# Meta rows of the four latent key and value chunks from raw fp32 tiles

### What does this kernel compute?

```python
hn = _rmsnorm(concatenate([meta, x]), attn_norm_w)     # 16 meta rows ahead of 512 token rows
proj = hn @ w_in                                       # a_q, a_k, a_v, a_g, b_cq, b_ckv, b_kr, b_g
...
qB  = _rmsnorm(b_cq, mla_q_norm_w) @ w_uq              # 512 latent columns
kvB = _rmsnorm(b_ckv, mla_kv_norm_w) @ w_ukv           # 256 latent columns -> 2048 columns
k_nope, vB = kvB[..., :128], kvB[..., 128:]
...
h = h + concatenate([oA, oB]) @ w_out
```

### What does the change do?

The meta rows of chunks 22 to 25 come from unsplit fp32 rows (`ckvm_full`) against the raw tiles. One group of four matmuls for each chunk, two tiles by two halves of 256 columns, each into its own 32 partitions of the bank, stands ahead of the last token block of the chunk's second tile. ScalarE and VectorE add the two tiles' parts in halves. The raw slots of these chunks are given back when TensorE has finished the last tile in them. The split tokens `metaT`, which no matmul read any more, go with their copy, fill and difference; the tile `meta_full` takes their space, so that addresses stay.

```diff
-SIGNED_AT, META_UNITS, FULL_UNITS = 16, 4 * KC + 2, 41
+SIGNED_AT, META_UNITS, FULL_UNITS = 16, 107, 41
...
-        metaT = sb("metaT", [P, META_UNITS, META], F32R)
-        meta_full = sb("meta_full", [P, FULL_UNITS, META])
+        meta_full = sb("meta_full", [P, META_UNITS, META])
...
-        ckvmT = over("ckvmT", [P, 2, FULL], MISC + 16384, F32R)
+        ckvm_full = over("ckvm_full", [P, 2, 2 * META], MISC + 16384)
...
             elif c in range(22, 26):
                 if c % 2 == 0:
+                    quad_use[len(loads)] = B[c] + 3 + 1 + 4
                     load(SPLIT, 4)
...
-            def project_meta(m, k, lhs, cols=CW, K=KC, slot=None):
-
-                if k == 0:
-                    pe.wait_ge(s_mevac, max(m, 4) if m else 1)
-                slot, dst = k % 4 if slot is None else slot, meta_of(m)[1][0:FULL, 0:cols]
-                mm(dst, lhs, w_hi[:, slot, 0:cols], start=(k == 0), stop=False)
-                last = mm(dst, lhs, w_lo[:, slot, 0:cols], start=False, stop=(k == K - 1))
-                if k == K - 1:
-                    last.then_inc(s_meta, 1)
+            def meta_latent(m, f):
+
+                pe.wait_ge(s_mevac, max(m, 4))
+                slot, _, target = raw_at[f]
+                pe.wait_ge(s_raw[slot], target)
+                if m % 2 == 0:
+                    pe.wait_ge(s_raw_2nd[(m - 3) // 2], 16)
+                for k in range(2):
+                    for half in range(2):
+                        last = mm(meta_quarter(meta_of(m)[1], k, half), ckvm_full[:, k],
+                                  raw_of(f + k)[:, half * CW // 2:(half + 1) * CW // 2], start=True, stop=True)
+                last.then_inc(s_meta, 1)
...
             for c in range(4):
                 for k in range(2):
                     for t in range(NT):
-                        if t == NT - 1:
-                            project_meta(3 + c, k, ckvmT[:, k], K=2, slot=(2 * c + k) % 4)
+                        if t == NT - 1 and k == 1:
+                            meta_latent(3 + c, B[22 + c])
                         project(22 + c, k, t, ckvT_hi, ckvT_lo, K=2)
...
-                if m in (1, 2):
+                if m > 0:
                     for half in range(2):
-                        last = nc.scalar.activation(sum_of(m)[:, half * CW // 2:(half + 1) * CW // 2], meta_quarter(bank, 1, half), ACT.Copy)
+                        last = nc.scalar.activation(sum_of(m)[:, half * CW // 2:(half + 1) * CW // 2], meta_quarter(bank, 1, half)[0:rows], ACT.Copy)
...
-                    nc.scalar.activation(metaT[:, 1:4 * KC:4], meta_f[:], ACT.Copy).then_inc(s_metaH, 1)
...
-                        V.memset(metaT[:].bitcast(F32), 0.0)
-                        V.memset(meta_full[:], 0.0)
+                        V.memset(meta_full[:, 0:FULL_UNITS], 0.0)
...
-            dve.wait_ge(s_metaH, 1)
-            V.tensor_tensor(metaT[:, 3:4 * KC:4], meta_f[:], metaT[:, 1:4 * KC:4].bitcast(F32), ALU.subtract).then_inc(s_metaT, 1)
...
-            for f in range(2):
-                V.scalar_tensor_tensor(ckvmT[:, f, 32:32 + META], sc[0][:, (f + 1) * META:(f + 2) * META],
-                                       gain_ckv[:, f:f + 1], ckvmT[:, f, 0:META].bitcast(F32), ALU.mult, ALU.subtract).then_inc(s_ckvm, 1)
+            dve.sem_inc(s_ckvm, 2)
```

More of the change, by code:

```diff
@@ L51 @@
 CQ = 512
-FULL = 80
 LAM0 = 0.8 - 0.6 * math.exp(-0.3 * 0)
@@ L351, in build @@
         s_small2, s_out = sem("s_small2"), sem("s_out")
-        s_meta_in, s_metaF, s_metaH, s_metaT = (sem("s_" + n) for n in ("meta_in", "metaF", "metaH", "metaT"))
+        s_meta_in, s_metaF, s_metaT = (sem("s_" + n) for n in ("meta_in", "metaF", "metaT"))
         s_meta, s_mtmp, s_mevac, s_mstage, s_mst = (sem("s_" + n) for n in ("meta", "mtmp", "mevac", "mstage", "mst"))
@@ L555, in meta_quarter @@
             return bank[rows, half * CW // 2:(half + 1) * CW // 2]
-        def meta_window(unit):
-            return metaT[:, unit:unit + FULL // META].rearrange("p a b -> p (a b)")
         def head_T(b, h):
@@ L1672, in _ @@
                         nc.scalar.activation(meta_full[:, SIGNED_AT + 1 + n:SIGNED_AT + 24:3], meta_f[:, 0:8], ACT.Copy, scale=sign)
-                    nc.scalar.activation(meta_full[:, 1:16:2], meta_f[:, 8:16], ACT.Copy)
-                    nc.scalar.activation(metaT[:, 1:4 * KC:4], meta_f[:], ACT.Copy).then_inc(s_metaH, 1)
+                    nc.scalar.activation(meta_full[:, 1:16:2], meta_f[:, 8:16], ACT.Copy).then_inc(s_metaT, 1)
             evacuate(12, None)
@@ L1702, in _ @@
                     for f in range(2):
-                        last = nc.scalar.activation(ckvmT[:, f, 0:META], sc[0][:, (f + 1) * META:(f + 2) * META], ACT.Copy,
+                        last = nc.scalar.activation(ckvm_full[:, f, 0:META], sc[0][:, (f + 1) * META:(f + 2) * META], ACT.Copy,
                                                     scale=gain_ckv[:, f:f + 1])
@@ L2573, in _ @@
             dve.wait_ge(s_metaT, 1)
-            V.memset(ckvmT[:].bitcast(F32), 0.0)
+            V.memset(ckvm_full[:], 0.0)
             split_s_lo("x", 0)
@@ L2588, in sum_meta @@
                 dve.wait_ge(s_mtmp, m + 1)
-                if m in (1, 2):
+                if m > 0:
                     for half in range(2):
                         part = total[:, half * CW // 2:(half + 1) * CW // 2]
-                        last = V.tensor_tensor(part, meta_quarter(bank, 0, half), part, ALU.add)
+                        last = V.tensor_tensor(part, meta_quarter(bank, 0, half)[0:rows], part, ALU.add)
                     last.then_inc(s_mevac, 1)
                     return
-                for n in (2, 3) if m == 0 else ():
+                for n in (2, 3):
                     after(dve, V.tensor_tensor(total, bank[2 * META * n:2 * META * n + rows, 0:cols], total, ALU.add))
```

### Where does the old version spend its time?

How to read it: one execution, slowest core, us unless ns; L and a number is a source line. 1 busy time by engine, 2 the same in 40 slices (tenths; PEclk the granted TensorE clock), 3 DMA queues, 4 the chain that set the end, 5 groups by cost and what they waited for, 6 DMA issues and landing times.

```text
span 1584.3 us, 22135 instructions
## 1 busy us (share of the span) xinstructions
PE 1571.0 (99%) x8143; PEld 1278.2 (81%) x8143; DVE 887.5 (56%) x1846; ACT 812.3 (51%) x1695; POOL 675.9 (43%) x569
## 2 busy tenths in 40 slices
PE   9999999999999999999999999999999999999998
PEld 7788888888888888887777788888888878888886
DVE  4257658674357776468554442323355454876675
ACT  5456766764334455454444466444466665344561
POOL 5553434436666404575111035544444426664022
PEclk9999999999999999999999999999999999999999
DMA  9454656656887878858999858555554325625762
GB/s 344 132 176 98 154 120 165 159 112 150 194 198 187 234 244 272 218 194 171 262 255 306 204 178 282 174 137 142 159 158 127 113 69 141 153 80 156 243 239 106
DMA packets 139383, 285.41 MB, mean 180 GB/s; under 512 B 11227, under 2 KB 17820, under 8 KB 138604
## 3 DMA queue, kind: packets, MB, share of 16 engines
q1 hardware_dynamic: 85660, 164.49, 31.4%
q0 software_dynamic: 31664, 81.70, 25.4%
q10 hardware_dynamic: 21952, 37.81, 7.4%
HBM read 259.01 MB, written 92.06 MB: 222 GB/s over the span
## 4 chain that ended last, share of the span: by engine, by line
PE 87%; DMA 6%; POOL 3%; issue 1%; ACT 1%; DVE 1%; SPq 0%; DVEq 0%; POOLq 0%
PE acc L744 14%; PE acc L746 14%; PE acc L745 14%; PE turn L1239 3%; PE acc L926 3%; DMA sum_out<-in_swa_w_out 2%; POOL w_lo L1990 2%; PE acc L927 2%; PE acc L928 2%; PE sc L926 2%; PE turn L926 2%; PE sc L928 2%; PE sc L927 2%; PE turn L927 2%; PE turn L928 2%; PE acc L760 2%
## 5 line engine op out<-in xcount | busy, mean ns | idle before, releaser
L1990 POOL TENSOR_TENSOR w_lo<-w_raw,w_hi 128x512 fp32r<-128x512 f32 x341 | 509.8, 1505 | 649.1 <-ACT w_hi L1362 648.1
L1362 ACT ACTIVATE w_hi<-w_raw 128x512 fp32r<-128x512 f32 x565 | 354.1, 629 | 447.1 <-PE acc L746 176.3
L744 PE MATMUL acc<-w_hi,setA_hi 128*128 128x512 f32 (+1 forms) x820 | 331.0, 404 | 0.6 <-ACT stage L1376 0.4
L746 PE MATMUL acc<-w_hi,setA_lo 128*128 128x512 f32 (+1 forms) x820 | 316.0, 385 | 0.0
L745 PE MATMUL acc<-w_lo,setA_hi 128*128 128x512 f32 (+1 forms) x820 | 314.8, 384 | 0.0
L2415 DVE TENSOR_TENSOR w_lo<-w_raw,w_hi 128x512 fp32r<-128x512 f32 x224 | 154.8, 697 | 133.8 <-ACT w_hi L1362 133.2
L746 PEld LDWEIGHTS acc<-w_hi,setA_lo 128*128 128x128 f32 x820 | 153.9, 188 | 31.6
L744 PEld LDWEIGHTS acc<-w_hi,setA_hi 128*128 128x128 f32 x820 | 154.3, 188 | 28.5 <-issue 4.4
L745 PEld LDWEIGHTS acc<-w_lo,setA_hi 128*128 128x128 f32 x820 | 154.7, 189 | 24.2
L760 PE MATMUL acc<-setA_hi,w_hi 128*128 128x512 f32 x256 | 101.9, 398 | 0.0
L762 PE MATMUL acc<-setA_lo,w_hi 128*128 128x512 f32 x256 | 99.9, 390 | 0.0
(11 more groups left out here) (552 smaller groups left out, 3194.7 us busy)
## 6 DMA issues: line engine op xcount, KB each, us to landing
w_raw<-in_swa_w_in SPq DMA_DIRECT2D x35, 1024.0 KB, 7.4
w_raw<-in_w_in SPq DMA_DIRECT2D x32, 1024.0 KB, 5.3
w_raw<-sum_out SPq DMA_DIRECT2D x64, 256.0 KB, 4.5
sum_k<-in_w_in POOLq DMA_DIRECT2D x24, 512.0 KB, 6.5
sum_out<-in_swa_w_out POOLq DMA_DIRECT2D x24, 512.0 KB, 7.9
sum_v<-in_w_in POOLq DMA_DIRECT2D x24, 512.0 KB, 8.7
w_raw<-in_w_in SPq DMA_DIRECT2D x48, 256.0 KB, 5.5
sum_out<-in_w_out POOLq DMA_DIRECT2D x24, 512.0 KB, 6.9
```

What stands on the lines that cost most here:

```text
L744: mm(acc[t][:, 0:cols], hi[:, kc, rows], wh, start=(k == 0), stop=False)
L746: last = mm(acc[t][:, 0:cols], lo[:, kc, rows], wh, start=False, stop=(k == K - 1))
L1362: nc.scalar.activation(w_at(f)[0], raw_of(f), ACT.Copy).then_inc(done, 1)
L1990: nc.gpsimd.tensor_tensor(lo, raw_of(f), hi.bitcast(F32), ALU.subtract).then_inc(s_lo, 1)
```

### How fast was the old version?

| | |
|---|---|
| time, median of 3 | 1585.73 us |
| profiled execution: its own time, span | 1586.11 us, 1584.3 us |
| TensorE busy | 1571.0 us (99%) |
| VectorE, ScalarE, GpSimd busy | 887.5, 812.3, 675.9 us |
| TensorE's share of the chain that ended last | 87% |
| chunks 22 to 25 on TensorE | 960.20 to about 985.7 us |
| load of chunk 26's first four tiles issued | 963.01 us |
| four evacuations of chunk 24 on ScalarE | from 977.74 us, 2.46 us in all |
| store of chunk 23 (1 MB) issued | 973.86 us |
| matmuls on `ckvmT` | 16, 392 ns in the records |

### Did it help?

Change in run time: +0.25%.

The changed kernel took 1590.34 us (median of 8 runs, 1586.28 to 1593.30), the kernel before 1585.12 us beside it (8 runs, 1584.00 to 1588.01). The ratio is 1.0025, 95% interval 1.0014 to 1.0037: about 4 to 5 us slower.

The account below looks back on a forecast made before the run. The prediction took TensorE, 99% busy, to bound this stretch. It summed -0.55 (matmuls) + 1.3 (first held slot) + 0.4 (second) to about +1.2 us, giving 1587.0 us, range 1584.9 to 1589.0.

Parts of the forecast that it names:

- The matmuls: Latent key and value chunks on TensorE: four fp32 matmuls cost 0.78 us instead of 0.92 us, four chunks gaining 0.55 us.
- dropped copy, fill and difference: Split-token work on ScalarE and VectorE, on which TensorE did not wait there: removing it was put at nothing.
- The first late load: Next chunk's first weight quarter, landing at 978.6 to 980 us: TensorE stalls 0.6 to 1.9 us, middle 1.3, before fourth chunk.
- The second late load: Slot free after the fourth latent chunk: delays a copy ahead of the first attention turn, costing 0.4 us.
- The landing time: Time for a megabyte of weights to arrive after its DMA issue: taken as 5.5 us.
- The hiding: Ahead of the first attention turn: most of a copy's delay of about a microsecond is hidden, leaving 0.4 us.
- The strongest way to the other side: Stores slow both weight refills, holding up evacuations and attention's copies for 4 us or more: 1590 us; chance of slower 0.12.

### Why was the prediction wrong?

It forecast 1587.0 us, no change that matters; measured were 1590.34 us, with 1585.12 us for the kernel before.

**The main cause.** The kernel became slower because two raw weight slots are given back later, not because of its new matmuls. The change keeps the slots until TensorE has finished the last tile in them, because its meta matmuls read the raw tiles. The loads of chunk 26's first two quarters therefore go out 9.3 and 10.1 us later (972.35 and 986.44 us instead of 963.01 and 976.36). ScalarE, which rounds each raw tile before TensorE can use it and also copies TensorE's results out, waits 3.9 and 4.9 us at them, and behind it TensorE 1.35 and 3.16 us. With only this longer hold put into the kernel before, and none of the new matmuls, the kernel took 1590.99 us, 4.9 us over its own comparison. With the whole change but the slots freed about as early as before, it took 1587.18 us against 1586.26 us.

**The matmuls: right.** The forecast said that a chunk's four fp32 matmuls cost 0.78 us on TensorE instead of 0.92 us, and so gain 0.55 us in four chunks. The group measured 0.78 us again (1.69 us from 964.23 to 965.92 less four pitches of 0.227 us). TensorE's busy time fell from 1571.0 to 1569.4 us, by more than that; over a whole execution it is no measure of so small a gain (with only the hold added it was 1572.0 us). That the dropped copy, fill and difference were worth nothing was not measured by itself.

**The first late load: right.** Expected were a landing at 978.6 to 980 us and a stall of 0.6 to 1.9 us, middle 1.3 us, before the fourth chunk. It landed 6.05 us after its issue, at 978.41 us, a little before that range (TensorE had begun the latent chunks half a microsecond sooner, at 959.70 instead of 960.20 us), and TensorE waited 1.35 us.

**The second late load: the step that failed.** The prediction saw this load too, but put it at 0.4 us: a copy late by about a microsecond, most of it hidden. TensorE waited 3.16 us. The mechanism was there and the term was mis-sized, by the landing time.

- The landing time. The prediction gives no sum for its microsecond; the only landing time in it is 5.5 us, the median of four loads with other neighbours. At 986.44 us the load ran beside the 1 MB store of the fourth chunk (issued at 987.98 us) and an attention head's loads, and took 9.63 us. With that store issued after it, it took 6.4 us; the first late load, beside a 1 MB store but no head's loads, took 6.05 us. The Trainium skill (DMA: Bandwidth & Descriptors, section "Queues, rings and completion order") says that a DMA engine takes turns, packet by packet, between the queues that have work for it. The runs are in line with it, though no trace here shows the turns: the load on SyncE's queue slowed from 6.4 to 9.6 us when ScalarE's queue had a megabyte too, beside GpSimd's loads in both cases.
- The hiding did not fail. ScalarE works in program order, and the copy `qnT`, for which TensorE's next turn waits, stood right behind the rounding of the late tile. Of ScalarE's 4.93 us of waiting the first 1.8 us were hidden, and the other 3.16 us reached TensorE. By the same rows a landing within about 6.5 us (9.63 less 3.16) would have cost nothing, so a copy late by a microsecond would have been hidden whole; in the kernel with the store moved, at 6.4 us, TensorE waited 0.26 us.

With the two measured waits in place of 1.3 and 0.4 us the sum is -0.55 + 1.35 + 3.16 = 3.96 us, beside 4.3 us between the spans of the two profiles.

The neighbours were there to be seen in the kernel before, at the time at which the held slot comes free (about 985.7 us). ScalarE's timeline, then GpSimd's:

```profile
986.59 0.37 ACTq L1408 DMA_DIRECT2D kvb_d<-stage  x1
...
989.02 1.15 ACT L1362 ACTIVATE w_hi<-w_raw 128x512 fp32r<-128x512 f32 x2 [1.84 <-DVE stage_m L2604]
```

```profile
985.33 0.79 POOL L2094 DMA_DIRECT2D nat_q<-qb_d  x1
```

The second of the two roundings from 989.02 us is the one that needs the held slot's next load. The strongest way to the other side that the prediction named, both loads slowed by the stores for 1590 us, with a chance of 0.12, is what happened in the main by its second half: the first load was hardly slowed, and the second by the store together with the head's loads.

**What stays open.** With the whole change but the slots freed some 5 to 7 us earlier than in it (the second load then 3.3 us later than in the kernel before), the kernel still took 1589.69 us against 1586.10 us, 3.6 us more. There the profiled execution had a wait of 1.98 us behind a small store that landed late, and half the clock after it. The mean granted clock of its ten runs was 0.9978, against 0.9987 for the kernel before beside them; over 1588 us that is, as an estimate, 1.4 us. So the wait and the clock would make up most of the 3.6 us, but the wait was seen in one execution only.

### What carries over to other kernels?

When a consumer starts to read a prefetch buffer directly, price the later refill, not only the reader: find the next load's issue time, the moment at which its first user wants it, and what stands behind that user in its engine's program order. Take the landing time from a transfer with the same neighbours; a median over other moments is too short where a store and other loads run beside it. If the early reader can be moved ahead, so that the release stays where it was, nearly all of the loss goes: here 0.9 us was left (1587.18 against 1586.26 us), within the noise.

### What did the runs show of the hardware?

After a wait of TensorE of 1.98 us (the change with the slots freed earlier) and of 2.7 us (only the second slot held), the granted clock fell from 1.00 to 0.50, that is from 2.4 to 1.2 GHz, shortly after the work had started again. It stayed there for between three and four microseconds, and matmuls stood 0.43 us apart instead of 0.23. The windows of TensorE in the first case (stretch, length, busy, granted clock, DMA share, GB/s):

```profile
992.00:994.00 2.00, 1.64 (x8) 0.76 1.07 417
994.00:996.00 2.00, 2.00 (x7) 0.50 0.58 189
996.00:998.00 2.00, 2.00 (x11) 0.88 0.38 56
```

That is about 1.7 us of lost clock (0.24, 0.50 and 0.12 of 2 us), nearly a second wait of the same size. After the 3.16 us wait in the profile of the changed kernel the clock stayed at 1.00. So a wait of this size may cost once or almost twice.

The clock on record for every run points the same way. The mean granted clock was 0.9974 over the seven runs with only the second slot held and 0.9979 over the eight of the changed kernel, against 0.9987 over the runs of the kernel before beside the experiments and over the ten with only the first slot held, whose longest wait in that stretch was 1.3 us. Over 1588 us the differences to 0.9987 are, as an estimate, about 2 and 1.3 us. So a part of what the late second load costs is probably clock; the waits of these runs are not on record, and no run tested it alone.

A small transfer can be the one that pays: a 32 KB store took 6.9 us instead of 5.0 us beside a late 1 MB load, and the engine that waited to reuse its source held up TensorE.
